# A decoder step on eight cores: new orders in the queues of three engines, output product with the recurrent half first

## The diff under test

Four groups of edits. TensorE: some input steps change place among the vectors' halves and gate products, and in the output product the recurrent half goes first, with its sum ahead of the token mix and the gating half's sum inside the first pass. ScalarE: the two gate reads are functions of their own (`gate_r`, `gate_i`), the square of a is apart from the decays, and each is placed alone; for the input, scaling goes before squaring. VectorE: the scan is split into `term` and `scan`, with a later tile's taps between them; the series for the decay moves behind the row inputs; `turn("sc_f")` goes ahead of the last taps; the v pairs go ahead of scan 2, scan 3 ahead of the norm of v. The scan writes into `xc` instead of `rr`, so `rr` is awaited by `q_done` and `aa` by `scan_done`. PSUM banks and ring slots are dealt out anew for these orders.

```diff
+            inputs(0, 5)
+            inputs(1, 5)
             sum_x(0)
             sum_x(1)
-            inputs(1, 5)
+            inputs(0, 6)
             sum_x(2)
-            inputs(0, 6, 7)
             vector_half("sh_m", 0)
+            inputs(0, 7)
             vector_half("sh_m", 1)
             inputs(1, 6, 7)
             shift_strips()
             inputs(2, 0)
             shift_turn()
-            inputs(2, 1, 2)
+            inputs(2, 1, 2, 3)
             vector_half("gt_m", 0)
+            inputs(2, 4)
             pe.wait_ge(S["gates_in"], 16)
             pe.wait_ge(S["consts_set"], 13)
-            inputs(2, 3)
             gate_product("gr", 0, 0)
             vector_half("gt_m", 1)
             gate_product("gi", 1, 0)
-            inputs(2, 4, 5)
+            inputs(2, 5)
             gate_product("gr", 0, 1)
             inputs(2, 6)
             gate_product("gi", 1, 1)
             inputs(2, 7)
             vector_half("sc_f", 0)
-            inputs(3, 0, 1, 2, 3)
+            inputs(3, 0, 1, 2)
             gate_product("gr", 0, 2)
-            inputs(3, 4)
+            inputs(3, 3)
             gate_product("gi", 1, 2)
-            inputs(3, 5, 6, 7)
+            inputs(3, 4, 5, 6, 7)
             vector_half("sc_f", 1)
             project_pair("v", 0)
             project_pair("v", 1)
...
             vector_half("sh_f", 0)
             gate_product("gi", 1, 3)
             v_by_token("vt", 0, CHUNK)
+            vector_half("sh_f", 1)
             v_by_token("vts", CHUNK, TB)
-            vector_half("sh_f", 1)
             project_pair("yg", 0)
             project_pair("yg", 1)
             project_pair("u", 0)
             project_pair("u", 1)
+            sum_own("ss_rg", sq_own[:, JB:KD, :], JB, mean_h, {0: (S["rg_sq"], 1)})
             mix_tokens("mixs", 1, TB)
             mix_tokens("mix", 0, CHUNK)
-            sum_own("ss_sg", sq_own, JB, mean_h, {0: (S["sg_sq"], 1)})
             claim(pe, "out")
-            for k0, name in ((JB, "merged_sg"), (0, "merged_rg")):
+            for k0, name in ((0, "merged_rg"), (JB, "merged_sg")):
                 for o in range(KD):
                     if o % 4 == 0:
                         piece_landed(pe, ("out", o // 4))
...
                         if o == 0:
                             pe.wait_ge(S[name], k - k0 + 1)
                         last = mm(out_tile(o), w[:, k, P * (o % 4):P * (o % 4) + P], merged[:, k, :],
-                                  start=k == JB and o % 3 == 0, stop=k == JB - 1, skip_group_check=True)
-                    if k0 == 0:
+                                  start=k == 0 and o % 3 == 0, stop=k == KD - 1, skip_group_check=True)
+                    if k0 == JB:
                         last.then_inc(S["out_full"], 1)
-                if k0 == JB:
-                    sum_own("ss_rg", sq_own[:, JB:KD, :], JB, mean_h, {0: (S["rg_sq"], 1)})
+                    elif o == 3:
+                        sum_own("ss_sg", sq_own, JB, mean_h, {0: (S["sg_sq"], 1)})
             def ff_in(b):
...
-            def gate_values(j):
+            def gate_r(j):
                 b = j % 2
                 if j >= 2:
-                    act.wait_ge(S["h_kept"], j - 1)
-                for name, dst, bias in (("gr", rr, half_ra), ("gi", ig, half_ri)):
-                    when_full(act, f"{name}{j}")
-                    s.activation(groups(dst[:, b, 0:3 * GG], GG), three(f"{name}{j}", GG), ACT.Tanh,
-                                 bias=bias[:, j:j + 1], scale=0.5).then_inc(S["gate_act"], 1)
-                    act.wait_ge(S["gate_act"], 2 * j + 1 + (name == "gi"))
-                    act.sem_inc(free_of(f"{name}{j}"), 1)
+                    act.wait_ge(S["q_done"], j - 1)
+                when_full(act, f"gr{j}")
+                s.activation(groups(rr[:, b, 0:3 * GG], GG), three(f"gr{j}", GG), ACT.Tanh, bias=half_ra[:, j:j + 1],
+                             scale=0.5).then_inc(S["r_done"], 1)
+                act.wait_ge(S["r_done"], j + 1)
+                act.sem_inc(free_of(f"gr{j}"), 1)
+
+            def gate_i(j):
+                b = j % 2
+                if j >= 2:
+                    act.wait_ge(S["term_done"], j - 1)
+                when_full(act, f"gi{j}")
+                s.activation(groups(ig[:, b, 0:3 * GG], GG), three(f"gi{j}", GG), ACT.Tanh, bias=half_ri[:, j:j + 1],
+                             scale=0.5).then_inc(S["i_done"], 1)
+                act.wait_ge(S["i_done"], j + 1)
+                act.sem_inc(free_of(f"gi{j}"), 1)
             def decays(j):
                 b = j % 2
                 act.wait_ge(S["lam_step"], LAM_STEPS)
+                if j >= 2:
+                    act.wait_ge(S["scan_done"], j - 1)
                 s.activation(aa[:, b, 0:SCAN_W], rr[:, b, 0:SCAN_W], ACT.Exp, scale=decay[:, j:j + 1],
                              bias=decay[:, j:j + 1]).then_inc(S["decay_done"], 1)
                 act.wait_ge(S["decay_done"], j + 1)
                 s.activation(rr[:, b, 0:SCAN_W], rr[:, b, 0:SCAN_W], ACT.Tanh, scale=decay_n[:, j:j + 1],
                              bias=decay_n[:, j:j + 1]).then_inc(S["act_chain"], 1)
+
+            def square_a(j):
+                b = j % 2
                 act.wait_ge(S["ix_done"], j + 1)
                 s.activation(ig[:, b, 0:SCAN_W], aa[:, b, 0:SCAN_W], ACT.Square).then_inc(S["act_chain"], 1)
-                table_of(ACT.Sqrt)
...
             first_tap(0)
             first_tap(1)
-            gate_values(0)
+            gate_r(0)
+            gate_i(0)
             decays(0)
+            gate_r(1)
+            square_a(0)
+            gate_i(1)
+            table_of(ACT.Sqrt)
             roots(0)
+            first_tap(2)
             table_of(ACT.Tanh)
-            gate_values(1)
             decays(1)
-            first_tap(2)
+            square_a(1)
+            gate_r(2)
+            gate_i(2)
+            table_of(ACT.Sqrt)
             roots(1)
             table_of(ACT.Tanh)
-            gate_values(2)
             decays(2)
+            square_a(2)
             first_tap(3)
+            table_of(ACT.Sqrt)
             roots(2)
             table_of(ACT.Tanh)
             with_shift(vT, vT, T_V, ACT.Identity, S["v_scaled"], S["v_done"])
-            gate_values(3)
+            gate_r(3)
+            gate_i(3)
             decays(3)
             act.wait_ge(S["v_done"], 2 * JB)
             act.dma_start(v_d, vT[:]).then_inc(S["v_stored"], 16)
             for i, (r, use) in enumerate(((P, "vt"), (TB, "vts"))):
                 when_full(act, use)
                 s.activation(v_tok[0:r, i, :], bank_of(use)[0:r, :], ACT.Copy).then_inc(free_of(use), 1)
+            square_a(3)
+            table_of(ACT.Sqrt)
             roots(3)
...
+            act.wait_ge(S["h_kept"], JB)
+            act.wait_ge(S["rg_done"], 1)
+            s.activation(sq_own[:, JB:KD, :], RG[:], ACT.Square).then_inc(S["rg_sq"], 1)
+            root("ss_rg", N_RG)
             act.wait_ge(S["sg_done"], 2 * JB)
             s.activation(sq_own[:, 0:JB, :], SG[:], ACT.Square).then_inc(S["sg_sq"], 1)
             root("ss_sg", N_SG)
-            act.wait_ge(S["rg_done"], 1)
-            s.activation(sq_own[:, JB:KD, :], RG[:], ACT.Square).then_inc(S["rg_sq"], 1)
-            root("ss_rg", N_RG)
...
             def gate_input(j):
                 b = j % 2
-                dve.wait_ge(S["gate_act"], 2 * j + 2)
+                dve.wait_ge(S["i_done"], j + 1)
                 v.scalar_tensor_tensor(xc[j][:, 0:SCAN_W], ig[:, b, 0:SCAN_W], 1.0, xc[j][:, 0:SCAN_W], ALU.add, ALU.mult
                                        ).then_inc(S["ix_done"], 1)
...
-            def scan(j):
+            def term(j):
+
                 b = j % 2
                 dve.wait_ge(S["root_done"], j + 1)
                 dve.wait_ge(S["ix_done"], j + 1)
                 v.tensor_tensor(xc[j][:, 0:SCAN_W], ig[:, b, 0:SCAN_W], xc[j][:, 0:SCAN_W], ALU.mult
                                 ).then_inc(S["term_done"], 1)
+            def scan(j):
+                b = j % 2
                 dve.wait_ge(S["term_done"], j + 1)
                 v.tensor_copy(xc[j][:, SEED:SEED + 1], par_at(C_H0 + j)).then_inc(S["seeded"], 1)
                 dve.wait_ge(S["seeded"], j + 1)
                 dve.wait_ge(S["a_kept"], 3 * j + 3)
-                v.tensor_tensor_scan(rr[:, b, 0:SCAN_W], aa[:, b, 0:SCAN_W], xc[j][:, 0:SCAN_W], 0.0, ALU.mult, ALU.add
+                v.tensor_tensor_scan(xc[j][:, 0:SCAN_W], aa[:, b, 0:SCAN_W], xc[j][:, 0:SCAN_W], 0.0, ALU.mult, ALU.add
                                      ).then_inc(S["scan_done"], 1)
...
-            row_in(0)
+            root_x(0)
+            root_x(1)
             turn("sh_m")
             v.tensor_copy(sh[:], turned[:]).then_inc(S["ada_ready"], 1)
             dve.wait_ge(S["ada_ready"], 1)
             biased(sh[:, :, 0:2], "sh_m").then_inc(S["sh_ready"], 1)
             dve.wait_ge(S["sh_ready"], 1)
```

(119 more changed lines are left out.)

## The program it belongs to

```
hm = rms_norm(x, g_mix) * (1 + sc_m) + sh_m                  # x: 1032 x 1024, f32; sc, sh, gt from silu(c) @ w_ada
xr, yg, u, v = split(hm @ w_in)                              # four times 512 columns
xc = causal_conv(xr, width 4)                                # "taps"
r, i = sigmoid(xc @ w_ra), sigmoid(xc @ w_ri)                # block-diagonal, "gr" and "gi"
a = exp(8 * r * log_sigmoid(lru_l));  h = scan(a, sqrt(1 - a*a) * i * xc)
rg = h * gelu(yg)                                            # recurrent half
sg = u * (tril(w_s) @ layer_norm(v) + b_s)                   # gating half, per chunk of 128
x = x + gt_m * (concat(rms_norm(rg), rms_norm(sg)) @ w_out)
x = x + gt_f * (relu((rms_norm(x) * (1 + sc_f) + sh_f) @ w_ff1) ** 2 @ w_ff2)
y = rms_norm(x, g_final)                                     # also returned: conv rows, last h, rows of v
```

## Baseline

| what | value |
|---|---|
| time, median of three | 323.44 us |
| the profiled execution | 324.01 us, its span 322.5 us |
| spans of the eight cores | 318.8 to 322.5 us |
| TensorE busy, share | 284.9 us, 88% |
| VectorE, ScalarE, GpSimd busy | 127.5, 82.5, 10.4 us |
| TensorE busy from 188 to 313 us | 125.0 us |
| granted clock 60-84, 84-89, 89-106, 106-113, 127-135, 158-167, 167-180, 188-313 us | 1.00, 0.81, 0.85, 0.76, 0.79, 0.74, 0.79, 1.00 |
| gr2, six records; gi2 right after | 2.67 us; 1.91 us |
| inputs behind gi1 and behind gr2, six records each; the ones before gi1 | 3.15 and 2.95 us; 1.90 us |
| first v pair; second | 4.03 us; 5.67 us |
| eight records of the first group sum (ss_sg); of the second | 2.17 us; 0.94 us |
| taps of tile 2; scan 3 | start at 102.10 us; at 155.34 us |
| a feed-forward block | 3.77 us in, 3.71 us out |

### Profiler output for the unedited kernel

One profiled execution on the slowest core, in us unless ns is written; L12 is line 12 of the kernel. 1 busy time (PEld: TensorE's weight loads), 2 busy tenths in 40 slices (PEclk: granted clock), 3 DMA queues, 4 the chain that ended last, 5 costly groups with the idle time before them and its releaser, 6 DMA issues.

```text
span 322.5 us, 5697 instructions; the slowest of 8 cores (318.8 to 322.5 us)
## 1 busy us (share of the span) xinstructions
PE 284.9 (88%) x2166; PEld 237.6 (74%) x2166; DVE 127.5 (40%) x301; ACT 82.5 (26%) x119; POOL 10.4 (3%) x43
## 2 busy tenths in 40 slices
PE   1489899999598796999659799999999999999992
PEld 0356565555355466779559799999999989899991
DVE  3044458285524739438840444111111111211146
ACT  2145652024844474479010130000000000000001
POOL 2000000011002001000000000000000000000000
PEclk9997999999969799899958999999999999999997
DMA  7999999999946007079999999987787885850001
GB/s 166 304 327 320 353 316 329 319 334 352 331 185 260 2 0 262 0 270 318 325 313 334 338 348 337 350 302 268 265 290 269 295 278 198 291 205 3 0 2 69
DMA packets 12747, 79.25 MB, mean 246 GB/s; under 512 B 1440, under 2 KB 3632, under 8 KB 6704
## 3 DMA queue, kind: packets, MB, share of 16 engines
q1 hardware_dynamic: 12400, 78.51, 72.1%
q10 hardware_dynamic: 288, 0.35, 0.3%
q0 software_dynamic: 32, 0.02, 0.0%
HBM read 78.02 MB, written 0.85 MB: 245 GB/s over the span
## 4 chain that ended last, share of the span: by engine, by line
PE 73%; DVE 9%; issue 6%; ACT 5%; DMA 4%; SPq 1%; DVEq 1%; ACTq 0%
PE psum L627 19%; PE psum L643 18%; PE psum L429 12%; PE psum L604 6%; PE psum L476 5%; PE psum L448 5%; PE psum L487 4%; DMA xin<-x 4%; DVE xc L958 2%; PE psum L516 2%; DVE rs L1019 1%; ACT L669 1%; DVE row L928 1%; DVE ig L994 1%; SPq L305 1%
## 5 line engine op out<-in xcount | busy, mean ns | idle before, releaser
L429 PE MATMUL psum<-hm,w_xr_sb 128*128 128x344 f32 x192 | 66.5, 496 | 0.2 <-issue 0.2
L627 PE MATMUL psum<-hf,ring 128*128 128x138 f32 x512 | 63.2, 280 | 0.0
L627 PEld LDWEIGHTS psum<-hf,ring 128*128 128x128 f32 x512 | 61.5, 189 | 0.8 <-issue 0.8
L643 PE MATMUL psum<-hidden,ring 128*128 128x136 f32 x512 | 61.8, 279 | 0.0
L643 PEld LDWEIGHTS psum<-hidden,ring 128*128 128x128 f32 x512 | 60.4, 190 | 0.1
L429 PEld LDWEIGHTS psum<-hm,w_xr_sb 128*128 128x128 f32 x192 | 39.0, 209 | 23.1 <-issue 8.9
L1157 DVE TENSOR_TENSOR pre<-psum,rs 128x272 f32<-128x272 f32 x16 | 7.1, 442 | 81.9 <-PE psum L627 81.7
L814 ACT ACTIVATE sq_own<-x 128x408 f32<-128x408 f32 (+1 forms) x3 | 1.5, 506 | 120.0 <-DVE x L1033 120.0
L487 PE MATMUL psum<-hm,ring 128*128 128x138 f32 x192 | 25.1, 294 | 2.8 <-DVEq L966 2.8
L487 PEld LDWEIGHTS psum<-hm,ring 128*128 128x128 f32 x192 | 24.5, 200 | 3.9 <-issue 3.8
L476 PE MATMUL psum<-xc,gates_sb 128*128 128x346 f32 x48 | 18.2, 521 | 6.2 <-ACTq L732 3.6
(11 more groups left out here) (134 smaller groups left out, 207.6 us busy)
## 6 DMA issues: line engine op xcount, KB each, us to landing
ring<-pieces SPq DMA_DIRECT2D x32, 1024.0 KB, 10.0
ring<-pieces SPq DMA_DIRECT2D x15, 2048.0 KB, 18.8
xin<-x SPq DMA_DIRECT2D x8, 516.0 KB, 15.5
ring<-scales SPq DMA_DIRECT2D x8, 512.0 KB, 12.6
w_xr_sb<-w_xr SPq DMA_DIRECT2D x8, 256.0 KB, 18.9
x<-x SPq DMA_DIRECT2D x1, 544.0 KB, 19.7
y<-y_out SPq DMA_DIRECT2D x2, 272.0 KB, 2.1
gates_sb<-gates SPq DMA_DIRECT2D x1, 512.0 KB, 19.3
```

The source lines that it names most:

```text
L429: last = mm(bank[:, i, :], w_xr[:, k, P * j:P * j + P], hm[:, k, XG * i:XG * i + XG], start=k == 0, stop=k == KD - 1)
L627: last = mm(bank_at(6 + b % 2)[:, EXT * c:EXT * c + EXT], w[:, k, P * c:P * c + P], hf[:, k, :], start=k == 0 and (b > 0 or c == 0), stop= ...
L643: last = mm(out_tile(o), w[:, c, P * o:P * o + P], hidden[:, b % 2, c, :], start=b == 0 and c == 0 and o % 3 == 0, stop=final and c == 1, ...
```

## Forecast, written ahead of the run

TensorE was taken to bound the kernel, busy 284.9 of 322.5 us. Waits 17.8 plus slow clock 9.8 minus 6 kept back gave 21.6 us, so 323.4 - 21.6 = 301.8 us; predicted 302 us, 297 to 309.

## Timing with the edit

Faster: a run takes 7.8% less time than it did.

The changed kernel takes 298.14 us (median of four runs, 297.96 to 298.38) where the kernel before takes 323.32 us (323.18 to 323.44): a ratio of 0.9223, 95% interval 0.9205 to 0.9241. The forecast was 302 us, 297 to 309. In some executions some cores of the chip ran at a mean granted clock near 0.88 and took longer; the times here are of executions without such cores, and the last experiment, which has none, is read on its cores of the usual clock (0.95 to 0.97).

A forecast was written before the change was run, and what follows sets the result against it.

The forecast's parts named there:

- The waits: Before 188 us: ScalarE 3.6 us, taps 2.6, transposition 2.8, two group sums 4.4 + 4.4; 17.8 us to take away.
- The taps of tile 2: Start without the decays ahead of them, at about 93 instead of 102 us, and end just as gr2 wants them.
- The clock: Gate records, the output product's first half and other stretches run slow behind waits; about 9.8 us to gain.
- The reserve: Kept back from the gain: 4 us of new waits and 2 us of slow clock.
- The other side: VectorE's tighter row delays the fourth tile, gaps lower the clock, waits return elsewhere: about 324 us; within 2% 0.04.
- The output and the transfers: Gating half's sum and merge hide under 7.8 us of products; transfers follow 7.5 us blocks, held several in advance.
- The first merge of the recurrent half: Before the output product: with the half's sum, root and inverse it leaves about 2.5 us, partly filled by the token mix.

The follow-up runs named there:

- the last experiment: Kernel before with only the twelve small steps of the decay series moved behind the second row input; ratio to before 0.9953 (0.991 to 0.9995).

## Looking back

### Why the prediction was right, and where its terms were off

The main cause of the 25.2 us: in the old order TensorE, the engine that bounds the kernel, stood still at six places before the feed-forward blocks, 17.8 us in all, while VectorE or ScalarE did work that could have come later, and behind five of them its products ran at a lower clock. The new order takes away 13.9 us of standing still and 11.8 us of slow products (TensorE busy 284.9 us before, 273.1 us after, with the same instructions). Both parts were shown by runs, as told below.

**The waits (right).** The prediction held that 17.8 us of waits could be taken away by order alone. Put back one at a time into the changed kernel, the orders cost this: gating half first in the output product 307.92 us (+9.8), ScalarE's reads of tile 1's gates behind the root of tile 0 305.83 us (+7.7), scan 0 ahead of the taps of tile 2 301.78 us (+3.6), the transposition of sc_f behind the last taps 304.56 us (+6.4). Each brought back the wait that was named, of 3.6 + 2.2, 5.3, 2.9 and 6.2 us. The four sum to 27.5 us, more than the whole gain, so they aren't independent: the earlier TensorE arrives, the longer it stands before an edit that was put back (6.2 us where the old kernel waited 2.8). Scan 3, moved ahead of the norm of v, was not put back alone. The taps of tile 2, estimated at about 93 us by the prediction, start at 90.0.

**The clock (right).** The prediction took 9.8 us of slow products as caused by the waits; the rows that it names add up to 10.3. 11.8 us went, and the 1.7 us between 5.41 and 3.7 us of the early stretch told of below are the difference. In the old kernel the granted clock was 1.00 from 104 to 106.4 us, while TensorE waited 2.56 us, then 0.73 and 0.66 in the two stretches behind; behind the longest wait (4.43 us) it was 0.50 for the sum, the next wait and the first 5 us of the output product. At 0.50, six gate records took 3.80 us instead of 1.9. 0.50 is the lower of the clock's two levels, 1.2 GHz instead of 2.4. The Trainium skill, in "TensorE: Matmul & The Clock Gate", section "What's actually happening", says that being throttled is the default and activity releases it; this trace agrees, with 0.50 behind the wait of 4.43 us and 1.00 where products fill it. With unused products in the waits of the old kernel, and no order changed, the clock stayed at 1.00 and the time fell to 316.39 us. That shows the direction: the clock fell because TensorE stood still. Of about 10 us of slow products only 6.9 us of time came back so, since TensorE then arrived sooner at places that another engine bounds: the six filled stretches take 19.3 us where the waits took 17.8, and two new waits (1.37 and 0.37 us, for ScalarE's reading of a gate) stand behind them. Filling and ordering differ by 18.3 us (316.39 against 298.14): the fillers keep the clock, but only the order takes the waits and the early stretch away.

**What the prediction left out.** It counted nothing before the first gate product. There, VectorE's queue held twelve tiny steps of the decay series, and a sum that waits for ScalarE, ahead of the copy that TensorE needed for its next small product: on the slowest core a wait of 1.50 us, then twelve input records in 5.41 instead of 3.7 us. Up to the shift strips the slowest cores of the two traces differ by 3.45 us, the median cores by 2.2 us. With the series alone moved in the old kernel the wait fell to 0.16 to 0.7 us, the records to 3.9 us on every core, and the shift strips came 1.9 us earlier on the median core. This is the step that missed: a term of 2.2 to 3.45 us that wasn't in the sum, most of the 3.7 us between 301.8 and 298.14 us.

**The reserve.** 4 us of new waits and 2 us of slow clock were kept back. The waits that are left between start and feed-forward come to 6.5 us (2.3 on taps, 1.4 on row inputs, 1.2 on strips, 1.6 on the rest); the slow clock to nothing, as the granted clock was 1.00 in every stretch from 24 to 287 us. None of these short waits, 1.28 us at most, lowered it. So 5.3 us of new waits (6.5 without the strips' 1.2) and no slow clock stand against the 6 us kept back. Put together: 17.8 us of old waits less 5.3 of new ones, and 1.7 us less in front of the early strips (2.9 to 1.2), make 14.2 us, where TensorE's idle time fell by 13.9; slow products make 10.3 + 1.7 us, where its busy time fell by 11.8. The spans differ by 25.7 us.

**The other side.** The feared case was that VectorE's tighter row delays the fourth tile. It did in part: that tile's inputs were complete at 106.7 us and VectorE took them up at 110.29 us, because it stood at a product for tile 2 that needed ScalarE's square. TensorE had the second half of the sc_f vector and the v pairs to do in between, and of 3.6 us of delay a wait of 1.28 us reached it.

**The output and the transfers (right).** The first merge of the recurrent half was forecast to leave about 2.5 us; TensorE waited 0.59 us for the mix and 0.40 us for the merge, and the gating half was ready before the first pass ended. The feed-forward blocks start 26 us earlier and not one waits for its weights; they take 3.77 + 3.71 us each as before.

### What to carry to other kernels

When one engine bounds the kernel, look in its list of waits for each place where another engine does something later-needed first (a scan before the next tile's taps, an expensive half before a cheap one), and move the item that the bounding engine waits for ahead; price such a wait at its length plus the slow products behind it, here 3.6 us for a wait that grew by 2.2 us. Price the beginning too: small steps in a queue can stand in front of a 0.4 us copy that everything waits for. Idle time that can't be removed may be filled with unused products to keep the clock, but part of the time so won (here 3 of 10 us) is lost again where the next release is fixed.

### What was not expected of the hardware

On the slowest core of the old kernel a wait of only 1.50 us was followed by a slow stretch (5.41 us for twelve input records; granted clock 0.71 from 24.6 to 30.5 us), while on four other cores of the same execution the same wait was longer, 2.11 to 2.12 us, and the records took 3.9 us. So at this length the wait alone doesn't say whether slow products follow. Waits of 1.28 and 0.87 us in the changed kernel were followed by none; behind 2.53 to 2.59 us in front of the gate product of tile 2, all eight cores of the old kernel needed 2.67 to 3.57 us for six records. How long the slow stretch lasts varies too: behind 2.56 us the clock averaged 0.73 over 2.6 us, behind a chain of 4.43 and 2.19 us it stayed at 0.50 up to 172 us, nearly 5 us into the output product. Unused products of 104 columns, back to back, were enough to hold it at 1.00.
